# Two mixers of a two-block transformer: attention heads placed among the dense products, and gate sums as a 65th row of the scores

## The diff under test

Both mixers are now one list of work on TensorE. The columns of the input projection are regrouped so that a chunk holds q and k of four heads, and another chunk the values (`FUSED_CHUNKS`). After the first two chunks (the opening) and a lead of `LEAD` pieces, head steps begin; behind step i stand `FILL[i]` pieces, each one unit of a chunk for one token tile (six matmuls of 512 columns, where the chunk is that wide), then pieces of the output projection that need only rows mixed early (`OUT_EARLY`). The pieces left over, and the output units that need the last rows, follow behind the head steps. Rotary is done by VectorE straight out of PSUM. In mixer c, the memory heads go first, and q and k have a 65th column, ones for q and the running sums of the gates for k, turned with them; so the two matmuls per query tile that added the sums are gone (one small group of three matmuls makes the sums of all heads). With a mask, the first query tile is scored against the first 128 keys only.

```diff
+        FUSED_CHUNKS = {
+            "mix_b": [[(0, GRP), (MIX, GRP)], [(2 * MIX, HALF)], [(GRP, GRP), (MIX + GRP, GRP)],
+                      [(2 * MIX + HALF, HALF)], [(2 * GRP, GRP), (MIX + 2 * GRP, GRP)]],
+            "mix_c": [[(0, GRP), (MIX, GRP)], [(2 * MIX, HALF)], [(3 * MIX, HEADS1 + MEMW)],
+                      [(GRP, GRP), (MIX + GRP, GRP)], [(2 * GRP, GRP), (MIX + 2 * GRP, GRP)],
+                      [(2 * MIX + HALF, GRP)]],
+        }
+        LEAD = {"mix_b": 3, "mix_c": 10}
+        FILL = {"mix_b": [8, 0, 8, 0, 5] + [0] * 15, "mix_c": [6, 0, 5, 0, 4, 0, 4, 0, 3, 0, 4, 0, 0, 0, 2, 0, 2, 0, 0, 0]}
+        OUT_ORDER = {"mix_b": [0, 1, 2, 3], "mix_c": [6, 7, 0, 1, 2, 3, 4, 5]}
+        OUT_EARLY = {"mix_b": 2, "mix_c": 4}
+        TURN_AT = {"mix_b": {18: 0, 20: 1}, "mix_c": {9: 3, 13: 0, 17: 1, 20: 2}}
+
+        def quanta(kind):
+
+            todo = [("in", d, t, u) for d in range(2, len(FUSED_CHUNKS[kind])) for t in range(TT)
+                    for u in range(CHUNK_UNITS)]
+            todo += [("out", k, t, 0) for k in range(OUT_EARLY[kind]) for t in range(TT)]
+            cut, at = [], 0
+            for n_ in [LEAD[kind]] + FILL[kind]:
+                cut.append(todo[at:at + n_])
+                at += n_
+            return cut, todo[at:]
...
 TensorE, the scores:
-                        f = h.get("forget")
-                        last = mm(S[:, t, :], q, qk[0:dh, b, TT * P:2 * TT * P], start=(t == 0),
-                                  stop=(f is None), skip_group_check=True)
-                        if f is not None:
-
-                            for st in range(TT):
-                                n = SEQ - st * P
-                                last = mm(S[:, t, st * P:SEQ], fgt_rows[:, st, f:f + 1].to_broadcast([P, P]),
-                                          upto[:, 0:n], start=False, stop=(st == TT - 1), skip_group_check=True)
+                    w = P if h["mask"] and t == 0 else SEQ
+                    last = mm(S[:, t, 0:w], q, qk[0:kd, b, TT * P:TT * P + w], start=(t == 0), stop=True,
+                              skip_group_check=True)
...
 TensorE, the list of work:
+                dense(cut[0])
+                for step in range(n_heads + 4):
+                    if step < n_heads:
+                        h = heads[step]
+                        if "taken" in h:
+                            for t in range(TT):
+                                pe.wait_ge(g_taken[t], g + h["taken"])
+                        if "prep" in h:
+                            prepared()
+                        if "sums" in h:
+                            copied(sums_at[0])
+                        turned_qk.append(turn_qk(h))
+                    if 0 <= step - 3 < n_heads:
+                        turned_p.append(turn_p(heads, step - 3, base))
+                    if kind == "mix_c" and step == 2:
+                        running_sums()
+                    turn_y(step)
+                    if 0 <= step - 1 < n_heads:
+                        score(heads, step - 1, base, turned_qk)
+                    if 0 <= step - 4 < n_heads:
+                        weigh(heads, step - 4, base, turned_p)
+                    dense(cut[step + 1])
+                turn_y(n_heads + 4)
+                early = OUT_EARLY[kind]
+                dense(quanta(kind)[1])
+                for t in range(TT):
+                    for k in range(early, nk):
+                        out_of(k, t)
...
 VectorE, masked scores (one instruction for both tiles before, and one maximum):
+                    v.scalar_tensor_tensor(sc[:, b, 0, 0:P], S[:, 0, 0:P], h["scale"], m[:, 0, 0:P], ALU.mult, ALU.add)
+                    v.scalar_tensor_tensor(sc[:, b, 1, :], S[:, 1, :], h["scale"], m[:, 1, :], ALU.mult, ALU.add)\
+                     .then_inc(s_taken, 1)
+                    dve.wait_ge(s_taken, base + j + 1)
+                    v.tensor_reduce(mx[:, TT * j:TT * j + 1], sc[:, b, 0, 0:P], AX_X, ALU.max, negate=True)
+                    v.tensor_reduce(mx[:, TT * j + 1:TT * j + 2], sc[:, b, 1, :], AX_X, ALU.max, negate=True)\
+                     .then_inc(mx_ready, 1)
...
 VectorE, rotary out of PSUM (mixer b, for each q and k chunk and token tile):
+                    v.tensor_tensor(tmp[:, 0], raw[:, :, 0, :], cs, ALU.mult)
+                    v.tensor_tensor(tmp[:, 1], raw[:, :, 1, :], sn, ALU.mult)
+                    v.tensor_tensor(tmp[:, 2], raw[:, :, 1, :], cs, ALU.mult)
+                    v.tensor_tensor(tmp[:, 3], raw[:, :, 0, :], sn, ALU.mult).then_inc(g_taken[t], 1)
+                    dve.wait_ge(g_taken[t], g + d + 1)
+                    parts = tmp.rearrange("p k (b h) d -> p k b h d", b=2)
+                    for b in range(2):
+                        v.tensor_tensor(dst[:, b, :, 0, :], parts[:, 0, b], parts[:, 1, b], ALU.subtract)
+                        ins = v.tensor_tensor(dst[:, b, :, 1, :], parts[:, 2, b], parts[:, 3, b], ALU.add)
...
 VectorE, ones beside q (ScalarE copies the sums beside k):
+                def ones_column():
+                    rows = proj[:, :, QC:KC].rearrange("p t (h d) -> p t h d", d=DH1 + 1)
+                    link(v.memset(rows[:, :, :, DH1], 1.0))
```

More of the change, by code:

```diff
@@ L330, in chunks_of, with used_by @@
             return [(c0, min(HALF, width - c0)) for c0 in range(0, width, HALF)]
+        QC, KC, VC = 0, HEADS1 * (DH1 + 1), 2 * HEADS1 * (DH1 + 1)
+        GRP = 4 * DH1
+        FUSED_CHUNKS = {
[19 more added lines that the diff above has]
+            return cut, todo[at:]
+        def used_by(kind):
+            cut, _ = quanta(kind)
+            got, n_ = [], 2 * CHUNK_UNITS
+            for part in cut:
+                n_ += sum(q[2] == TT - 1 for q in part)
+                got.append(n_)
+            return got
         MIXERS = ("mix_a", "mix_b", "mix_c", "nsa", "stick", "conv", "moba")
@@ L336, in build, with widths_of @@
         OUT_K["mix_b"] = B_OUT // P
+        def widths_of(kind):
+            if kind in FUSED_CHUNKS:
+                return [sum(w for _, w in pieces) for pieces in FUSED_CHUNKS[kind]]
+            return [w for _, w in chunks_of(2 * MEMW if kind == "mem_kv" else WIDTH[kind])]
         unit_cols = []
@@ L793, in mixer_out, with turn_qk, score @@
                 down(HID_PAIR, nk)
+            def turn_qk(h):
+                kd = h.get("kd", h["dh"])
+                tiles = [proj[:, t, h["q"]:h["q"] + kd] for t in range(TT)]
+                if h["k"][0] != "cmp":
+                    tiles += [rows_of(h["k"], t, kd) for t in range(TT)]
+                transposes(tiles, c["T"])
+                return c.up("T") - 1
+            def score(heads, j, base, turned_qk):
+                h, b = heads[j], j % 2
+                kd = h.get("kd", h["dh"])
+                copied(turned_qk[j])
+                if base + j >= 1:
+                    pe.wait_ge(s_taken, base + j)
+                for t in range(TT):
+                    q = qk[0:kd, b, t * P:(t + 1) * P]
+                    if h["k"][0] == "cmp":
+                        last = mm(S[:, t, 0:N_CMP], q, kc_t[:, h["k"][1], :], start=True, stop=True,
+                                  skip_group_check=True)
+                        continue
+                    w = P if h["mask"] and t == 0 else SEQ
+                    last = mm(S[:, t, 0:w], q, qk[0:kd, b, TT * P:TT * P + w], start=(t == 0), stop=True,
+                              skip_group_check=True)
+                last.then_inc(s_full, 1)
@@ new lines, in turn_p @@
+            def turn_p(heads, j, base):
+                h, b = heads[j], j % 2
+                pe.wait_ge(p_ready, base + j + 1)
+                if h["k"][0] == "cmp":
+                    tiles = [pr[:, b, t, 0:N_CMP] for t in range(TT)]
+                elif h["mask"]:
+                    tiles = [pr[:, b, 0, 0:P], pr[:, b, 1, 0:P], pr[:, b, 1, P:SEQ]]
+                else:
+                    tiles = [pr[:, b, t, kt * P:(kt + 1) * P] for kt in range(2) for t in range(TT)]
+                transposes(tiles, c["T"])
+                return c.up("T") - 1
@@ new lines, in weigh @@
+            def weigh(heads, j, base, turned_p):
+                h, b, dh = heads[j], j % 2, heads[j]["dh"]
+                copied(turned_p[j])
+                if base + j >= 1:
+                    pe.wait_ge(o_taken, base + j)
+                for t in range(TT):
+                    if h["k"][0] == "cmp":
+                        last = mm(O[:, t, 0:dh], pt[0:N_CMP, b, t * P:(t + 1) * P],
+                                  vc[0:N_CMP, h["v"][1], :], start=True, stop=True, skip_group_check=True)
+                        continue
+                    kts = [0] if h["mask"] and t == 0 else [0, 1]
+                    for kt in kts:
+                        at = (0, P, 2 * P)[t + kt] if h["mask"] else (kt * TT + t) * P
+                        last = mm(O[:, t, 0:dh], pt[:, b, at:at + P], rows_of(h["v"], kt, dh),
```

(145 more changed lines are left out.)

298 lines of the change are left out of this document (186 added, 112 removed).

## What the kernel has to compute

```python
SEQ, D_MODEL, HEAD_DIM, N_MIX_HEADS, MIX_WIDTH, MEM_WIDTH = 256, 1024, 64, 12, 768, 256

def mixer_b(h, mem_n, w_mem_kv, cos, sin, w_in, w_out):      # w_in 1024 x 2560, w_out 512 x 1024
    q, k, v, q_mem = jnp.split(h @ w_in, [MIX_WIDTH, 2 * MIX_WIDTH, 3 * MIX_WIDTH], axis=-1)
    q, k = apply_rope(q, cos, sin), apply_rope(k, cos, sin)
    # 12 heads in 3 groups of (window, dilation) = (128, 1), (512, 4), (2048, 16): out, lse of each
    wts = jax.nn.softmax(jnp.stack(lses, axis=0), axis=0)
    merged = jnp.sum(wts[..., None] * jnp.stack(outs, axis=0), axis=0)
    y = jnp.concatenate([merged, memory_attention(q_mem, mem_n, w_mem_kv)], axis=-1)   # 4 heads
    return y @ w_out

def mixer_c(h, mem_n, w_mem_kv, w_in, forget_bias, w_out):   # w_in 1024 x 2572, w_out 1024 x 1024
    q, k, v, f_logit, q_mem = jnp.split(h @ w_in, [...], axis=-1)
    log_f = jax.nn.log_sigmoid(f_logit + forget_bias)
    c = jnp.cumsum(log_f, axis=1)                            # one column for each of 12 heads
    # s[q, k] = q . k * scale + c[q] - c[k], causal softmax, p @ v
    y = jnp.concatenate([att, memory_attention(q_mem, mem_n, w_mem_kv)], axis=-1)
    return y @ w_out
```

## Baseline

| | us |
|---|---|
| time, median of 3 runs | 3630.45 (3622.78 to 3641.8) |
| the profiled execution, its own time | 3635.5 |
| its span | 3633.8 |
| TensorE matmul busy | 3422.1 (94%) |
| TensorE weight load busy | 2941.6 (81%) |
| VectorE busy | 2006.5 (55%) |
| ScalarE busy | 1654.3 (46%) |
| DMA bandwidth, mean | 152 GB/s |

### Profiler output for the unedited kernel

One profiled execution on the slowest core, in us unless ns is written; L12 is line 12 of the kernel. 1 busy time (PEld: TensorE's weight loads), 2 busy tenths in 40 slices (PEclk: granted clock), 3 DMA queues, 4 the chain that ended last, 5 costly groups with the idle time before them and its releaser, 6 DMA issues.

```text
span 3633.8 us, 52244 instructions
## 1 busy us (share of the span) xinstructions
PE 3422.1 (94%) x19558; PEld 2941.6 (81%) x19558; DVE 2006.5 (55%) x2711; ACT 1654.3 (46%) x2475; POOL 206.5 (6%) x239
## 2 busy tenths in 40 slices
PE   7998999998999999999998999899979998999899
PEld 6976989866988976898976987779758877887697
DVE  5555655573556654555555556555555555555564
ACT  4434544443444434444434444444444446445553
POOL 1011010000001000101000002000000000001100
PEclk9998999995999998999998999899989999999999
DMA  6652656540555541455553555135524540455254
GB/s 196 197 180 84 208 175 190 191 150 16 175 186 173 191 157 47 145 185 180 185 176 117 174 181 169 41 116 188 178 75 139 183 165 23 154 182 180 87 183 153
DMA packets 391595, 551.98 MB, mean 152 GB/s; under 512 B 35856, under 2 KB 218208, under 8 KB 391424
## 3 DMA queue, kind: packets, MB, share of 16 engines
q1 hardware_dynamic: 387616, 536.10, 45.6%
q0 software_dynamic: 2976, 10.81, 0.9%
q10 hardware_dynamic: 832, 2.74, 0.2%
HBM read 548.47 MB, written 1.05 MB: 151 GB/s over the span
## 4 chain that ended last, share of the span: by engine, by line
PE 80%; DVE 11%; ACT 3%; DMA 3%; issue 1%; SPq 1%; POOL 0%; DVEq 0%; ACTq 0%; POOLq 0%
PE G L630 14%; PE G L634 13%; PE G L631 13%; PE G L722 10%; PE G L724 10%; PE G L723 10%; DVE ring_lo_sb L1482 4%; PE T L606 3%; PE S L821 2%; PE O L857 1%; PE G L998 1%; ACT ring_hi_sb L1067 1%; SPq L446 1%; DVE act_hi_sb L1496 1%; DVE act_lo_sb L1506 1%
## 5 line engine op out<-in xcount | busy, mean ns | idle before, releaser
L1482 DVE TENSOR_TENSOR ring_lo_sb<-ring_sb,ring_hi_sb 128x1024 fp32r<-128x1024 f32 (+2 forms) x992 | 1205.7, 1231 | 716.7 <-ACT ring_hi_sb L1067 698.2
L1067 ACT ACTIVATE ring_hi_sb<-ring_sb 128x1024 fp32r<-128x1024 f32 (+1 forms) x1024 | 1062.8, 1048 | 917.6 <-DMA ring_sb<-ffn_w_down 223.0
L722 PE MATMUL G<-act_hi_sb,ring_hi_sb 128*128 128x256 f32 x3072 | 860.2, 280 | 2.6 <-DVE ring_lo_sb L1482 2.0
L724 PE MATMUL G<-act_hi_sb,ring_lo_sb 128*128 128x256 f32 x3072 | 855.3, 278 | 0.0
L723 PE MATMUL G<-act_lo_sb,ring_hi_sb 128*128 128x256 f32 x3072 | 855.1, 278 | 0.0
L630 PE MATMUL G<-ring_hi_sb,hid_hi_sb 128*128 128x512 f32 x1456 | 583.8, 401 | 14.4 <-DVE hid_lo_sb L1515 11.3
L631 PE MATMUL G<-ring_lo_sb,hid_hi_sb 128*128 128x512 f32 x1456 | 582.0, 400 | 0.0
L634 PE MATMUL G<-ring_hi_sb,hid_lo_sb 128*128 128x512 f32 x1456 | 581.2, 399 | 0.0
L722 PEld LDWEIGHTS G<-act_hi_sb,ring_hi_sb 128*128 128x128 f32 x3072 | 576.4, 188 | 5.8 <-DVE ring_lo_sb L1482 5.0
L724 PEld LDWEIGHTS G<-act_hi_sb,ring_lo_sb 128*128 128x128 f32 x3072 | 576.8, 188 | 0.0
L723 PEld LDWEIGHTS G<-act_lo_sb,ring_hi_sb 128*128 128x128 f32 x3072 | 576.0, 187 | 0.0
(11 more groups left out here) (214 smaller groups left out, 2684.3 us busy)
## 6 DMA issues: line engine op xcount, KB each, us to landing
ring_sb<-ffn_w_gate_up SPq DMA_DIRECT2D x704, 256.0 KB, 4.0
ring_sb<-ffn_w_down SPq DMA_DIRECT2D x352, 256.0 KB, 3.7
ring_sb<-mlp_w_up SPq DMA_DIRECT2D x256, 256.0 KB, 3.7
ring_sb<-mlp_w_down SPq DMA_DIRECT2D x256, 256.0 KB, 3.6
ring_sb<-a_w_in SPq DMA_DIRECT2D x48, 256.0 KB, 4.0
ring_sb<-sb_w_in SPq DMA_DIRECT2D x48, 256.0 KB, 4.1
ring_sb<-moba_w_in SPq DMA_DIRECT2D x48, 256.0 KB, 4.1
ring_sb<-b_w_in SPq DMA_DIRECT2D x40, 256.0 KB, 4.2
```

The source lines that it names most:

```text
L722: mm(dst, hi, act_hi[:, kt, :], start=(kt == 0 and f == 0), stop=False, skip_group_check=True)
L724: last = mm(dst, lo, act_hi[:, kt, :], start=False, stop=(kt == KT - 1), skip_group_check=True)
L1067: fn(ring_hi[:, s_, :, 0:w], ring[:, s_, :, 0:w], ACT.Copy).then_inc(hi_ready, 1)
L1482: v.tensor_tensor(ring_lo[:, s_, :, 0:w], ring[:, s_, :, 0:w], ring_hi[:, s_, :, 0:w], ALU.subtract).then_inc(lo_ready, 1)
```

## A guess before measuring

TensorE was taken to bound both mixers, below full speed in the dilated one's heads at clock 0.50. Terms of about 40 us (forgetting) and 23 us (dilated) made 63 us, so 3567 us; predicted 3563 us, range 3528 to 3605.

## Timing with the edit

The edit saved 1.2% of the run time.

| | before | after |
|---|---|---|
| time, median | 3634.99 us (4 runs) | 3589.36 us (4 runs, 3580.55 to 3594.05) |
| ratio to before | | 0.9875 (95% interval 0.984 to 0.991) |
| the profiled execution's span | 3633.8 us | 3592.3 us |
| dilated mixer, in the profile | 173.7 us | 165.2 us |
| forgetting mixer, in the profile | 179.4 us | 155.5 us |

The kernel is 1.25% faster, about 45 us. The two mixers account for 32 us of the 41.5 us between the profiled spans. A mixer's duration is taken from the first transposes of its normalized rows to those of the feed-forward part behind it.

The account below looks back on a forecast made before the run.

Parts of the forecast that it names:

- the sum of terms: Whole kernel: 40 us from the forgetting mixer plus 23 us from the dilated mixer, 63 us, so 3567 us.
- Dilated mixer, the clock: Dilated mixer's fifteen steps without dense lumps: clock falls to 0.50; were it kept throughout, another 25 to 30 us would go.
- Dilated mixer, start and tail: Dilated mixer: 23 us in all, from about five head steps (11), narrower scores (4), the start and the tail (8).
- The five steps: Dilated mixer: only about five head steps, near the dense lumps, gain 2.2 us each, 11 us.
- the narrower scores: First query tiles score 128 columns instead of 256: 3 us in the forgetting mixer, 4 in the dilated mixer.
- the 8 us for start and tail: Dilated mixer: the start and the tail together gain 8 us; the tail showed 4.80 us idle before.
- Forgetting mixer: Forgetting mixer: about 40 us, from gate sums (20), first-head idle (5), low clock (9), tail (5 to 8), narrower scores (3).
- The gate sums: Forgetting mixer: removing 96 gate-sum matmuls, 25.0 us of overlapping busy time, takes about 20 us off the path.
- The low clock around the first head and the tail: Forgetting mixer: the low clock behind the first head's idle goes (some 9 us); early output quarters cover most of the tail (5 to 8).
- The way in which it could have ended slower: Both mixers: in-order engines tie lumps to the head chain, about 36 steps wait 3 us each, 108 us, 3670 us; slower 0.04.

## Afterwards

### Why the prediction was right in its direction and too large in its size

The kernel became faster by 1.25%, about 45 us, where the sum of terms said 63 us and the forecast of 3563 us meant 67 to 72. The largest cause of the gain is work taken off TensorE by narrower scores: alone they made the kernel before 26.5 us faster (16 to 36). The other 19 us or so come from the 65th row and the placing of heads among dense products together. Putting the gate sums back as matmuls cost the changed kernel 13 us, and with all of the input projection ahead of the heads again it took 3606.8 us, 17 us more. With the 26.5 us these make 56 us, more than the whole, as each of the two was measured with the other in place. Without the other they gave about 2 us (65th row) and 5 us (placing). Each figure has an interval of some 10 us to either side or more, so in the whole kernel this is likely, and in the forgetting mixer the profiles show it: 167.0 us with neither, 167.9 and 166.2 us with one, 155.5 us with both.

- **Dilated mixer, the clock (right, its start in part luck).** The prediction said that the clock would fall to 0.50 once the dense pieces run out, so that only about five head steps gain. That came: some 96 us at half clock became 72 us. With matmuls added to the fifteen bare steps the mixer's mean clock rose from 0.78 to 0.95 and it took 160.1 in place of 165.2 us, with 21 us more work in it. So bare steps of heads (transposes, scores over 64 rows, values of 64 columns) do not bring back the 2.4 GHz level once it is lost, although TensorE shows 10.00 busy of 10 us. What took it away is open: it fell in a wait of 4.06 us that the prediction did not have, one step behind the last dense pieces, and with the pieces dealt evenly it fell in the 4.72 us wait where they then ended. Fourteen bare steps pay up to 4.54 us each where 2.42 us were measured at full clock. By these numbers the change leaves, as an upper estimate, 30 us. The Trainium skill, "TensorE: Matmul & The Clock Gate", section "What's actually happening", has it that activity releases the throttle. The added matmuls agree with it; busy time in the profile is no measure of that activity, since 10.00 of 10 us busy went on at 0.50.
- **Dilated mixer, start and tail (the step that failed).** 23 us were forecast, 8.5 us measured. The five steps and the narrower scores came as said (some 12 us from the clock, 4.6 us with the narrower scores alone), but in place of the 8 us for start and tail idle time grew by 6 us, from 17.2 to 23.4. The idle time around the first heads shrank (4.3 us between 790 and 810 us before, 1.7 us between 770 and 800 us after), but VectorE's rotary of the last chunk, 4.7 us in one piece, made a new one of 4.06 us. The wait at the merge stayed at 4.80 us to the digit, because the only dense pieces left at that point need the merge's own result or stand behind all heads. And the early output pieces gave 5 us back: the idle time behind the output product rose from 2.45 to 7.44 us, and fell to 2.45 us when these pieces were taken away, with which the mixer was 3.7 us shorter.
- **Forgetting mixer (mis-sized).** 40 us were forecast (the terms add up to 42 to 45), 23.9 us measured. The gate sums were put at 20 us from 25.0 us of overlapping busy time; put back, they lengthen the mixer by 10.7 us, as a third of their columns belongs to the narrower scores and as they held the clock a little higher (0.94 against 0.90). For this effect on the clock the prediction had no term. Where no dense pieces stood between the heads this effect, and a wait of 8.15 us at the first head, took all of the gain: with the 65th row and all of the input projection first, the mixer's clock was 0.80 and it took 167.9 us, against 0.93 and 167.0 us with narrow gate sums as matmuls. The narrower scores were put at 3 us and gave 12.4 us there alone. The low clock around the first head and the tail was to vanish; the head of it did, but new stretches came with new waits, so that some 31 us at half clock are left of 34. The longest waits on ScalarE are 2.05 us each: one is its splitting of two weight units between a head's exponentials and the next copy, the other follows exponentials that waited for VectorE's maxima. TensorE's idle time rose from 12.5 to 18.8 us.
- **Other mixers (missed).** The score helper is shared. The selecting attention took 221.2 us before and 217.3 us on average in seven profiles with narrow scores (215.5 to 219.1), the last mixer 142.2 and 139.2 us (136.4 to 142.3). A mixer whose code did not change moved from 167.7 to 165.2 us in the same profiles, and of the kernel before there is one profile, so some 3 us each are likely and not shown.
- **The way in which it could have ended slower (did not come).** It had some 3 us of TensorE waiting at each of 36 head steps, 108 us (added to the forecast sum that is 3675 us, not 3670). In fact most steps wait for nothing, and TensorE's idle time grew by 12.5 us in both mixers together, against 45 us less busy time.

On balance the placing's gain was not filled waits but the clock: without it TensorE's idle time was 22.8 us in the dilated and 16.6 us in the forgetting mixer, with it 23.4 and 18.8 us, while the time at half clock was some 90 and 67 us without and 72 and 31 us with it. Left open are what takes the clock down where the dense pieces end, the pieces or the wait, and the split of the gain between the two selecting mixers.

### What to carry to other kernels

Before work is moved under a stretch to fill it, ask whether the stretch is waiting or only slow. Here attention was busy at half clock, and dense matmuls in every step brought the full clock back; pieces bunched in the first five of twenty steps helped only about those, and even 21 us of useless matmuls in the bare ones did not lengthen the kernel (3591.2 against 3589.4 us). And before matmuls are removed from a stretch, ask whether the rest of it keeps the clock: without dense pieces between the heads, the forgetting mixer was no shorter without its gate sums (167.9 against 167.0 us). Independent work placed in an in-order engine's queue (a rotary of 4.7 us, two weight splits of 2 us together) becomes a wait of nearly that length for whatever is behind it, so it is cut to the slack of a step. And products done early shorten the run that had covered the next chain: look at the idle time behind the stage as well as in it.

### What the runs showed of the hardware

- In the kernel before, TensorE was busy for 50.00 of 50 us at 0.50 of its clock, in head steps of small f32 matmuls (the row below). In the changed kernel six matmuls of 128 rows by 512 columns added to each such step brought it from 0.66 in one stretch of 10 us to 1.00 in the next, in the middle of the same work.
- Two loads of ScalarE's tables, 1.28 us each, stand in the chain that leads to the merge. Both end before TensorE's 4.80 us of idle time begin (874.58 against 876.17 us); they delay VectorE's merge, and so TensorE only through it. The Trainium skill, "ScalarE: Activation LUTs", section "What ACT_TABLE_LOAD costs", gives about 1283 ns for one; this trace agrees.
- A stage whose code is the same moved by up to 6 us between profiled executions (136.4 to 142.3 us), with 7 to 24 us of it at half clock: a difference of that size in one profile is no effect by itself. The dilated mixer took 165.2 and 166.0 us in two profiles of the same code, so its differences of 3.7 to 5.1 us rest on two profiles and on the rows shown with them.

```profile
820.00:870.00 50.00, 50.00 (x173) 37.24 (x173) 18.36 (x41) 19.70 (x60) 0.00 (x0) 0.50 0.00 0
```
